# Shifted convolution copies from SBUF to SBUF instead of through DRAM

**Trace summary.** The page is one execution under the profiler, slowest core; times in us unless marked ns, Lnnn a source line. Parts: engine busy times, 40 slices in busy tenths (PEclk is TensorE's granted clock), DMA queues, the critical chain, the costliest instruction groups (busy, mean ns, idle before and its releaser), DMA issues.

```text
span 1548.0 us, 27951 instructions; the slowest of 8 cores (1528.4 to 1548.0 us)
## 1 busy us (share of the span) xinstructions
PE 1445.3 (93%) x8592; PEld 683.1 (44%) x8592; DVE 892.9 (58%) x1264; ACT 633.2 (41%) x1079; POOL 559.5 (36%) x664
## 2 busy tenths in 40 slices
PE   4668898989999999999999999999999999999997
PEld 2223443444544445444544445444544445444543
DVE  2258645677546665477635675376735676376733
ACT  5224754327643265433524244232634244142621
POOL 2115212425224352255324352253514353352523
PEclk9879999999999999999999999999999999999999
DMA  7998898885978768798794868778695878769571
GB/s 206 283 281 255 268 324 301 254 252 197 305 261 251 243 216 287 264 284 233 192 274 151 224 215 238 188 214 238 179 271 161 209 232 225 215 191 253 160 195 55
DMA packets 223856, 357.75 MB, mean 231 GB/s; under 512 B 68448, under 2 KB 109664, under 8 KB 223712
## 3 DMA queue, kind: packets, MB, share of 16 engines
q1 hardware_dynamic: 223568, 355.83, 78.3%
q0 software_dynamic: 144, 0.13, 0.1%
HBM read 295.19 MB, written 48.76 MB: 222 GB/s over the span
## 4 chain that ended last, share of the span: by engine, by line
PE 74%; DMA 10%; DVE 6%; issue 3%; ACT 2%; SPq 2%; POOL 2%; DVEq 0%; POOLq 0%; ACTq 0%
PE ps_pb L426 35%; PE ps_pb L686 12%; PE ps_pb L436 12%; PE ps_pb L841 7%; DMA sb_stg<-w 4%; DMA usc<-sb_u 4%; PE ps_pb L548 3%; DVE sb_U L554 2%; DVE sb_FP L561 2%; PE ps_pb L749 1%; PE ps_pb L758 1%; PE ps_pb L753 1%; SPq L539 1%; DMA sb_wn<-w_b 1%; DVE sb_wn L369 1%
## 5 line engine op out<-in xcount | busy, mean ns | idle before, releaser
L426 PE MATMUL ps_pb<-sb_hT,sb_wn 128*128 128x512 bf16 x2168 | 494.5, 383 | 14.0 <-DVE sb_wn L369 7.5
L426 PEld LDWEIGHTS ps_pb<-sb_hT,sb_wn 128*128 128x128 bf16 x2168 | 212.3, 99 | 268.0 <-issue 29.6
L686 PE MATMUL ps_pb<-sb_wn,sb_hT 128*128 128x512 bf16 x768 | 182.6, 395 | 29.4 <-ACT sb_wn L372 19.9
L426 PE MATMUL ps_pb<-sb_hT,sb_stg 128*128 128x512 bf16 x904 | 203.4, 379 | 1.6 <-ACT sb_yb L557 1.0
L436 PE MATMUL ps_pb<-sb_big,sb_wn 128*128 128x512 bf16 x728 | 169.4, 382 | 0.0
L985 POOL TENSOR_TENSOR sb_yb<-sb_FP 128x512 bf16<-128x512 f32 x64 | 81.2, 1269 | 178.1 <-DVE sb_FP L982 174.8
L686 PEld LDWEIGHTS ps_pb<-sb_wn,sb_hT 128*128 128x128 bf16 x768 | 76.7, 101 | 131.2 <-issue 49.6
L426 PEld LDWEIGHTS ps_pb<-sb_hT,sb_stg 128*128 128x128 bf16 x904 | 87.6, 98 | 104.6 <-issue 4.1
L563 POOL TENSOR_TENSOR sb_FP<-sb_FP,sb_yb 128x512 f32<-128x512 f32 x56 | 72.4, 1293 | 160.2 <-ACT sb_yb L557 160.2
L715 POOL TENSOR_SCALAR sb_Rbf<-sb_Tst,sb_gar 128x256 bf16<-128x256 f32 x128 | 66.7, 538 | 161.1 <-DVE sb_Tst L764 160.9
L596 POOL TENSOR_TENSOR sb_U<-sb_U,sb_FP 128x512 f32<-128x512 f32 x64 | 97.9, 1557 | 57.2 <-DVE sb_FP L582 57.2
(11 more groups left out here) (118 smaller groups left out, 2027.4 us busy)
## 6 DMA issues: line engine op xcount, KB each, us to landing
sb_wn<-w_b SPq DMA_DIRECT2D x354, 256.0 KB, 4.7
sb_stg<-w SPq DMA_DIRECT2D x152, 512.0 KB, 8.1
sb_stg<-w_b SPq DMA_DIRECT2D x198, 256.0 KB, 4.7
sb_big<-usc SPq DMA_DIRECT2D x256, 135.0 KB, 5.1
w_b<-sb_wn SPq DMA_DIRECT2D x88, 256.0 KB, 7.5
sb_U<-x SPq DMA_DIRECT2D x36, 512.0 KB, 7.7
out<-sb_U SPq DMA_DIRECT2D x32, 512.0 KB, 3.9
sb_xa<-x SPq DMA_DIRECT2D x28, 512.0 KB, 6.1
```

The costliest lines, as they stand in the source:

```text
L426: S.op("pe", lambda e, bi=bi, kc=kc, wap=wap: e.matmul(pb[bi][:], lhsT=wap[:, kc * 128:(kc + 1) * 128], rhs=hT[:, hbuf, kc, :], start=(kc ...
L686: S.op("pe", lambda e, bi=bi, kc=kc, s=s, wap=wap: e.matmul(pb[bi][:], lhsT=hT[:, hbuf, kc, s * 128:(s + 1) * 128], rhs=wap[:, (kc % 2) * ...
```

**Timings so far.**

| what | value |
|---|---|
| time, median of 3 runs | 1552.81 us (1550.95 to 1594.29) |
| the profiled execution's own time | 1549.6 us |
| its span, slowest core (all: 1528.4 to 1548.0) | 1548.0 us |
| TensorE (PE) busy | 1445.3 us, 93% |
| VectorE (DVE) busy | 892.9 us, 58% |
| ScalarE (ACT) busy | 633.2 us, 41% |
| GpSimd (POOL) busy | 559.5 us, 36% |
| SyncE's DMA queue, share of 16 engines | 78.3%, 355.83 MB |

**Task.**

```python
D_MODEL = 1024; BATCH = 16; SEQ = 2048; CONV_KERNEL = 31
h = rms_norm(x, norm_g[l])
proj = h @ w_in[l]
(c_val, c_gate, c_z, q, k, v, g_lr, g_r, m_conv, m_gla) = jnp.split(proj, IN_SPLITS, axis=-1)

# branch A
u = u_val * jax.nn.sigmoid(u_gate)
u = lax.conv_general_dilated(u, conv_w[:, None, :], window_strides=(1,),
        padding=[(CONV_KERNEL - 1, 0)], dimension_numbers=('NWC', 'WIO', 'NWC'),
        feature_group_count=CONV_WIDTH) + conv_b
u = jax.nn.silu(layer_norm(u, ln_g, ln_b))
y_conv = (u * jax.nn.silu(z)) @ w_proj

# branch B: o = gla_chunked(q, k, v, log_a), normed, gated, projected to y_gla
y = jax.nn.sigmoid(m_conv) * y_conv + jax.nn.sigmoid(m_gla) * y_gla
x = x + y @ w_out[l]
return rms_norm(x, final_g)
```

**Modification.** The scratch `usc` and the store into it go. The four shifted copies are read straight from u's buffer in SBUF. The old read from DRAM regrouped the channels (`u4[32g + p, b]` is channel 32b + p of the block). The new one takes the 128 partitions of u in order, so the columns of the two gate weights are put in the order `QUAD` when the inputs are packed: partition 4p + b of u then holds channel 32b + p. `u4` holds what it held.

```diff
-    usc_t = nc.dram_tensor("usc", [4, 128, 544], BF16, kind="Internal")
-    usc = usc_t.ap()
...
-            S.op("sp", lambda e, ub=ub: e.dma_start(out=usc[ub], in_=u[:, ub, :]),
-                 reads=[B["u"][ub]], writes=[B["usc"][ub]], dma_sem=usc_sems[ub])
 
         def shift(c):
             ub = c % 4
             for g in range(4):
-                src = bass.AP(usc_t, ub * 128 * 544 + g, [[544, 32], [32 * 544, 4], [1, 540]])
-                S.op("sp", lambda e, c=c, g=g, src=src: e.dma_start(
-                    out=u4[32 * g:32 * g + 32, c, :, 0:540], in_=src),
-                    reads=[B["usc"][ub]], writes=[B["u4"][c][g]], dma_sem=u4_sems[c][g])
+                S.op("sp", lambda e, g=g: e.dma_start(
+                    out=u4[32 * g:32 * g + 32, c, :, 0:540], in_=u[:, ub, g:g + 540]),
+                    reads=[B["u"][ub]], writes=[B["u4"][c][g]], dma_sem=u4_sems[c][g])
...
+QUAD = np.arange(128).reshape(4, 32).T.reshape(-1)
+
 def _pack_weights(w_in, w_conv_out, w_gla_out, w_out):
...
-        w[W_OF(U_CG(c))] = _unit(w_in, o_cgate + c * 128, 128, 128)
-        w[W_OF(U_CV(c))] = _unit(w_in, o_cval + c * 128, 128, 128)
+        w[W_OF(U_CG(c))] = _unit(w_in[:, o_cgate + c * 128 + QUAD], 0, 128, 128)
+        w[W_OF(U_CV(c))] = _unit(w_in[:, o_cval + c * 128 + QUAD], 0, 128, 128)
```

More of the change, by code:

```diff
@@ L246, in build_nc @@
         B["u4"] = [[Buf("u4_%d_%d" % (i, g)) for g in range(4)] for i in range(8)]
-        mk("usc", 4)
         PB = B["pb"]
@@ L509, in build_nc @@
         u4_sems = [[newsem("u4s_%d_%d" % (i, g)) for g in range(4)] for i in range(8)]
-        usc_sems = [newsem("usc%d" % i) for i in range(4)]
         MU, RS = 8, 9
```

**Predicted.** Transfers were taken to bound the first two tiles, TensorE the later ones. Gains of 4 us (tile 0), 6 us (tile 1) and 2 us (the rest) made 12 us: 1552.8 - 12 = 1541 us, 1527 to 1554 us 8 times in 10.

**Outcome.** The edit saved 0.86% of the run time.

The changed kernel takes 1538.33 us, the median of 20 runs, against 1554.2 us for 20 runs of the kernel before: a ratio of 0.9914, 95% interval 0.9900 to 0.9928, or some 13 us less.

A forecast was written before the change was run, and what follows sets the result against it.

The forecast's parts named there:

- The store's bytes set the gain in tile 0: Tile 0, gate stage with DMA engines 0.97 busy: dropping 1.1 MB of stores saves 3.9 us at 283 GB/s, put at 4 us.
- Tile 1 gains 6 us: Tile 1's gate stage: the sync queue, no longer stopped for 8.32 us, uses some of 12 us spare DMA time; 6 us.
- Tiles 2 to 7 give 2 us together: Six later tiles: TensorE sets the pace, so at most about 1.7 us a tile can return; 2 us for all.
- The copies cost what they did before: The 256 shifted transfers of 135 KB, now reading SBUF: count, bytes and 1,080-byte rows stay; no gain or loss put on them.
- The way to the other side: SBUF to SBUF runs slower: Tile 0's 32 copies, 16 us, take half as long again: 8 us more there and in tile 1; about 1558 us.

**Why the prediction was right, and for which reasons.**

The forecast was 1541 us, some 12 us less, within 2%; measured were 1538.33 us, a ratio of 0.9914, some 13 us less. The main cause of the gain is that the sync queue, which issues nearly every transfer in order, no longer stands still for the store of u. With the stores put back but nothing waiting for them, the kernel stayed at a ratio of 0.9927 to the kernel before. With the stores back in their old place, each waiting for its u, it was 0.9947, and with the copies waiting for the store's landing as well, 0.9948. The intervals of these ratios overlap; what separates them is the span from a core's first to its last instruction, as a mean over all cores and runs (standard errors about 1 us). It lies 14 to 15 us below that of the kernel before in the changed kernel, 13.1 us below with the stores that nothing waits for, and 6.8 us below with either of the two that wait. So the bytes are worth 1 to 2 us and the standing still some 6 us, the largest part. In the traces the gate stages of tiles 1 and 2 (the start of a tile, where u is made and copied, up to the convolution) went together from 85.7 us with the stores that nothing waits for to 93.7 us with those that wait for u. The kernel before had 91.3 us there, the changed kernel 84.8.

The 6.8 us that stay when the stores and both waits are back have two sources. Some 2.1 us are a side effect in the program. From tile 3 on the first matmul of the convolution waited for five semaphores before the change, VectorE's and those of the four copies. After it, it waits for VectorE's alone, because VectorE, which overwrites u's buffer four blocks later, has by then waited for the copies itself. From the start of the last v matmul to that of the first convolution matmul 1.02 us passed before and 0.59 us after, in each of the tiles 3 to 7 (means of eight cores). The gap is 1.02 us in the one other kernel with the five waits, which issues stores and copies later, and 0.59 us in the five others profiled alike, whatever their stops, their bytes or their copies' source; in tiles 1 and 2, where the kernel before has one wait too, it is 0.59 us there as well. The other 4.7 us are left for the copies' source, SBUF instead of DRAM. A kernel with copies from DRAM but neither stores nor stops agrees: its mean span lies 10.7 us below that of the kernel before, some 4 us short of the changed kernel.

That the total came out so near is in part luck: tile 1 was put 2.5 us too high and the later tiles some 3 us too low.

Point by point:

- *The store's bytes set the gain in tile 0 (4 us, as 1.1 MB at 283 GB/s).* The size was near, but the runs don't show the reason. Tile 0 gained 3.4 us in the traces, with cores that differ by 10 us and more. With all the bytes put back and nothing waiting for them it stayed as short (252.9 us, changed kernel 253.4), which speaks against the bytes. With both stops back as well, its part up to the convolution was 103.2 us against 104.6 us in the changed kernel and 106.1 us in the kernel before, so the stops aren't shown there either; the cause stays open. Nor did DMA time fall: on the slowest core it was 1212 us before and 1218 us after.
- *Tile 1 gains 6 us, because the sync queue is no longer stopped and uses idle DMA time.* The mechanism was right, the size too large: the gate stage lost 3.5 us, and 0.9 us of that was given back behind the convolution. What ends the stage's wait is the last load of v weights. It was issued 33.0 us into the stage before and 26.5 us after, and landed at 39.2 and 36.4 us. The gain in landing is less than that in issuing, since the load then took 9.9 us instead of 6.1; that it queued behind copies already out is likely, but was not tested.
- *Tiles 2 to 7 give 2 us together, since TensorE is busy 174.34 of 176 us from 700 to 876 us.* This was the step that failed. The row is true of the tiles from 3 on, where the gate stages lost 0.4 us each, the shorter list of waits told above. It was stretched to tile 2, whose gate stage lost 3.0 us. With the store and both stops put back the gate stages of tiles 1 and 2 rose to 46.9 and 46.3 us, while those from tile 3 on stayed at 41.7 us each: a late issue reaches TensorE in the early tiles alone. The program has 12 weight slots through tile 2 and 22 afterwards (`NB = 12`, `NX = 22`, `m_wide = 3 * N_U`), which would explain it; the early tiles also still cast weights, and neither was tested alone.
- *The copies cost what they did before.* Their count and bytes did, their time didn't: 90 ns a packet instead of 76, and 0.59 us to issue one instead of 0.43. And the source, on which the forecast put nothing, gave back some 4 to 5 us.
- *The way to the other side: SBUF to SBUF runs slower.* By the packets it did, yet it made the kernel no slower. With the copies of tiles 1 to 7 read from DRAM instead and no store, the kernel took 1543.92 us, ratio 0.9940 (0.9917 to 0.9963), against 1538.33 us and 0.9914 (0.9900 to 0.9928) with SBUF: what queued behind the copies from DRAM landed later (13.1 against 9.9 us for the last v load).

The Trainium skill ("DMA: Bandwidth & Descriptors", section "Where 436 GB/s comes from") says that transfers between HBM and SBUF are bound on the HBM side and those from SBUF to SBUF by the faster fabric. The traces agree in direction by the landings just given, but their packet times point the other way. None of the 40 slices of either profile page, before or after, reaches the 358 or 435 GB/s that the Trainium skill gives there for the two sides (the highest is 331 GB/s), so no run here tests it.

What stays open is where the source's 4.7 us lie when the store and both stops are in place: the gate stages of tiles 1 and 2 took 93.2 us there, no less than the 91.3 us before. There is only one trace of the kernel before, and the mean span of its cores, 1539.2 us, is some 5 us below the mean of that kernel's runs (1543.7 and 1544.5 us on two chips); the traces so show only 11.1 us of the 14 to 15. Whether the source counts by its HBM reads (295.19 MB before, 259.81 MB after) or otherwise wasn't separated, and the new order of the gate weights' columns, which every kernel with the SBUF copies shares, wasn't tested alone.

**What to carry to other kernels.**

Where one queue issues all transfers in order, ask of every store not how many bytes it moves but what stands behind its wait: here, by the mean spans, the bytes cost 1 to 2 us, and the stop for u, by what came late behind it, about 6. Read the limit of a stage from that stage: a stretch from tile 3's convolution to tile 4's said nothing of tile 2. And if a hop can't be dropped, it can be issued later: with all DRAM traffic kept, moving the stores and copies back by one block gave the gate stages of tiles 1 and 2 back 5.8 us, though tile 0 and the convolutions lost 3.5 us of it.

**What the runs showed of the hardware that was not expected.**

A packet's recorded time was no measure here of what a transfer costs those behind it. Packets of 1,080 bytes took 90 ns with SBUF as the source and 79 ns with DRAM in the same places, but the copies from DRAM landed 2.3 us later in tile 1's gate stage (medians of 10.4 and 8.1 us, means over cores), and the last load of v weights behind them took 3.2 us longer (13.1 and 9.9 us).

Also, stages with a few us without work showed a lower mean granted clock of TensorE: 0.982 over the gate stages of tiles 1 and 2 before, with waits of 3.4 and 2.9 us, and 1.000 after, with 1.0 and 0.7 us (means of eight cores).
